# Weight slots in two interleaved DMAs each, with a cap of three such halves in flight

### What does this kernel compute?

```python
parts = jnp.split(h @ w_in, np.cumsum(IN_SIZES)[:-1].tolist(), axis=-1)   # w_in 1024 x 7424
...
yb = jnp.einsum('bsnc,ncd->bsnd', ys, w_branch)                           # 3 x 512 x 1024
return jnp.sum(g * yb, axis=2) @ w_out                                    # 1024 x 1024

def conv_ffn(h, w_up, conv_w, conv_b, w_down):
    z = h @ w_up                                                          # 1024 x 5632
    S = z.shape[1]
    zp = jnp.pad(z, ((0, 0), (CONV_W - 1, 0), (0, 0)))
    zc = conv_b
    for j in range(CONV_W):
        zc = zc + zp[:, j:j + S] * conv_w[j]
    a, u = jnp.split(zc, 2, axis=-1)
    return (jax.nn.silu(a) * u) @ w_down                                  # 2816 x 1024
```

### Which lines change?

A slot is transferred by two DMAs: one of the partitions 0, 2, 4, ... and one of 1, 3, 5, ..., 512 KB each. Each buffer has one semaphore for either half, and whoever waited for the slot waits for both. Before SyncE issues such a half, it waits until the half that it issued three before has landed. The other loads, and the second halves of slots 0 and 1, are not counted by this cap.

```diff
+CUTS = 2
+AHEAD = 3
...
-        raw_in = [sem(f"raw_in{i}") for i in range(RAWS + MORE_RAWS)]
+        raw_in = [[sem(f"raw_in{i}_{j}") for j in range(CUTS)] for i in range(RAWS + MORE_RAWS)]
...
         def landed(n):
 
-            return raw_in[RAW[n][0]], 16 * RAW[n][2]
+            return [(s, 16 * RAW[n][2]) for s in raw_in[RAW[n][0]]]
+
+        def arrived(eng, n):
+
+            for part in landed(n):
+                eng.wait_ge(*part)
...
+            def every(x, i):
+                return x[i:P:CUTS, :]
+
+            issued = []
 
             def slot(n):
...
-                sp.dma_start(raw[b][:, :], ws[n]).then_inc(raw_in[b], 16)
+                for i in range(CUTS):
+                    if len(issued) >= AHEAD:
+                        sp.wait_ge(*issued[-AHEAD])
+                    sp.dma_start(every(raw[b][:, :], i), every(ws[n], i)).then_inc(raw_in[b][i], 16)
+                    issued.append(landed(n)[i])
...
             def second_half(n):
-                sp.dma_start(raw[n][:, SLOT // 2:SLOT], ws[n][P // 2:P, :].rearrange("p (b c) -> (p b) c", b=2)
-                             ).then_inc(raw_in[n], 16)
+                for i in range(CUTS):
+                    sp.dma_start(every(raw[n][:, SLOT // 2:SLOT], i),
+                                 every(ws[n][P // 2:P, :].rearrange("p (b c) -> (p b) c", b=2), i)
+                                 ).then_inc(raw_in[n][i], 16)
...
-                    pe.wait_ge(*landed(M_OF[slot]))
+                    arrived(pe, M_OF[slot])
```

More of the change, by code:

```diff
@@ L880, in _ @@
                 for i in range(2):
-                    pe.wait_ge(*((EV[f"v_in{i}"], 16) if kind == "r" else landed(M_OF[f"vi{i}"])))
+                    if kind == "r":
+                        pe.wait_ge(EV[f"v_in{i}"], 16)
+                    else:
+                        arrived(pe, M_OF[f"vi{i}"])
                 for k in range(KD):
@@ L1025, in hi @@
                         continue
-                    act.wait_ge(*landed(m))
+                    arrived(act, m)
                     if PLACE[m][1] is not None:
@@ L1058, in _ @@
                 else:
-                    act.wait_ge(*landed(n))
+                    arrived(act, n)
                 if i < 3:
```

### What did one profiled run look like?

The page is one execution under the profiler, slowest core; times in us unless marked ns, Lnnn a source line. Parts: engine busy times, 40 slices in busy tenths (PEclk is TensorE's granted clock), DMA queues, the critical chain, the costliest instruction groups (busy, mean ns, idle before and its releaser), DMA issues.

```text
span 319.8 us, 10397 instructions; the slowest of 8 cores (312.2 to 319.8 us)
## 1 busy us (share of the span) xinstructions
PE 279.6 (87%) x4760; PEld 242.0 (76%) x4760; DVE 140.3 (44%) x380; ACT 101.7 (32%) x205; POOL 1.1 (0%) x5
## 2 busy tenths in 40 slices
PE   8999989778768988999998989997868788889993
PEld 3788878667668986999887989776868748486841
DVE  1565897609972603013079736253123322222221
ACT  3646965010118114310263333253123111111231
POOL 0010000000000000000000000000000000000000
PEclk9999999999798799999999999999777688688887
DMA  6999999999899991899717999999999999999401
GB/s 178 320 314 310 341 339 336 329 335 336 287 286 323 324 340 41 240 317 328 301 38 229 340 328 339 341 347 335 347 308 343 336 335 311 357 329 342 184 0 33
DMA packets 16488, 91.53 MB, mean 286 GB/s; under 512 B 1853, under 2 KB 4797, under 8 KB 6461
## 3 DMA queue, kind: packets, MB, share of 16 engines
q1 hardware_dynamic: 15997, 90.21, 84.9%
q10 hardware_dynamic: 448, 0.66, 0.8%
HBM read 90.60 MB, written 0.26 MB: 284 GB/s over the span
## 4 chain that ended last, share of the span: by engine, by line
PE 79%; issue 10%; DVE 7%; ACT 2%; ACTq 0%; DVEq 0%
PE ps L711 38%; PE ps L647 8%; PE ps L992 7%; PE ps L648 7%; PE ps L649 7%; PE ps L887 2%; PE ps L745 2%; DVE wL L1246 2%; DVE ang L1227 2%; PE ps L820 1%; ACT wH L1029 1%; DVE memL L1227 1%; PE ps L730 1%; PE ps L825 1%; DVE msq L1220 1%
## 5 line engine op out<-in xcount | busy, mean ns | idle before, releaser
L711 PE MATMUL ps<-x2T,raw 128*64 128x66 f32 x1408 | 54.5, 251 | 13.4 <-issue 11.4
L711 PEld LDWEIGHTS ps<-x2T,raw 128*64 128x64 f32 x1408 | 53.5, 165 | 16.4 <-issue 14.3
L711 PE MATMUL ps<-hT,raw 128*64 128x66 f32 x1344 | 47.6, 233 | 14.0 <-issue 14.0
L711 PEld LDWEIGHTS ps<-hT,raw 128*64 128x64 f32 x1344 | 45.4, 148 | 16.9 <-issue 16.4
L1227 DVE SCALAR_TENSOR_TENSOR cv<-ps,par,cv 128x64 f32<-128x64 f32 x88 | 18.9, 277 | 59.0 <-ACT cv L1013 58.6
L1013 ACT ACTIVATE cv<-ps,par 128x64 f32<-128x64 f32 x44 | 14.2, 403 | 63.8 <-PE ps L711 63.8
L992 PE MATMUL ps<-raw,act 128*64 128x512 f32 x88 | 24.6, 712 | 0.0
L1013 ACT ACT_TABLE_LOAD x14 | 18.0, 1283 | 10.8 <-PE ps L711 8.9
L647 PE MATMUL ps<-hH,wH 128*128 128x512 f32 x48 | 19.4, 405 | 0.0
L649 PE MATMUL ps<-hH,wL 128*128 128x512 f32 x48 | 19.0, 395 | 0.0
L648 PE MATMUL ps<-hL,wH 128*128 128x512 f32 x48 | 18.9, 395 | 0.0
(11 more groups left out here) (251 smaller groups left out, 448.4 us busy)
## 6 DMA issues: line engine op xcount, KB each, us to landing
raw<-ws SPq DMA_DIRECT2D x76, 1024.0 KB, 13.3
xtok<-xw SPq DMA_DIRECT2D x1, 2048.0 KB, 19.9
vr<-ws SPq DMA_DIRECT2D x2, 1024.0 KB, 9.5
xg<-xT SPq DMA_DIRECT2D x3, 512.0 KB, 10.8
raw<-ws SPq DMA_DIRECT2D x4, 256.0 KB, 7.6
raw<-ws SPq DMA_DIRECT2D x2, 512.0 KB, 11.1
memT<-memT SPq DMA_DIRECT2D x1, 1024.0 KB, 6.9
decay<-decay SPq DMA_DIRECT2D x1, 528.0 KB, 14.1
```

What stands on the lines that cost most here:

```text
L711: last = pe.matmul(ps[SW * s:SW * s + SW, G[name].bank, T * a:T * a + T], v[:, k, c:c + SW], x(kk), start=kk == 0 and a == 0, stop=kk == t ...
```

### What were the times without the change?

| what | value |
|---|---|
| median of the runs | 324.89 us |
| the profiled execution, its own time | 321.65 us |
| its span on the slowest core (core 7) | 319.8 us |
| spans of the eight cores | 312.2 to 319.8 us |
| mean granted clock, cores 0 to 3 and 4 to 7 | 0.958 and 0.933 |
| TensorE matmul, busy | 279.6 us, 87% of the span |
| VectorE, ScalarE, busy | 140.3 us and 101.7 us |
| moved by the DMA engines | 91.53 MB, mean 286 GB/s |
| DMA packets | 16,488, of which 1,853 under 512 B |

### What was predicted before the run?

The prediction took the stream of weight slots and TensorE's work on them to bound the kernel in turn; 324.9 + 0.3 (issues, restarts) - 0.3 (more even landings) = 324.9 us, forecast as 324.5 us, range 317 to 333.

### Did it help?

Change in run time: +5.1%.

The changed kernel takes 338.5 us, against 322.52 us for the kernel before on the same chip: a ratio of 1.051 (95% interval 1.046 to 1.056). Both times are medians of all executions, while each ratio in this document compares only the executions in which neither group of four cores (0 to 3, 4 to 7) was slowed by a lower clock, so it is not quite the quotient of two medians. The profiled execution has spans of 324.3 to 336.4 us (before: 312.2 to 319.8 us). TensorE's mean granted clock on core 7 was 0.948 of its 2.4 GHz, against 0.915 before, so the clock doesn't explain the loss; it gave some time back.

What follows compares the result with a forecast made beforehand.

Steps and rivals of the forecast that it cites:

- a DMA's start-up is covered: At each half's issue, two others, 3.2 us of work, stay queued, covering 2.1 us of start-up with 1.1 us to spare.
- The rival: Engines drift apart beyond 1.1 us and run dry: 0.1 us for each of 156 halves, about 340 us; slower by over 2%: 0.23.
- Both pauses stay: The stream's two pauses, SyncE waiting for a free buffer, 23.4 and 20.8 us, remain, since they end with a buffer.
- The idle time before the FFN's matmuls, 11.4 us, stays as it is: In the FFN, TensorE's 11.4 us of idle time before its matmuls was to remain unchanged.
- the first sentence of the prediction: Across the kernel, the stream of weight slots and TensorE's own work on them bound the time in turn.
- TensorE begins on a slot no sooner: At each slot, TensorE waits for both halves, so its start comes no earlier; no gain.
- the cut and its extra DMAs cost nothing that shows: In the stream, more issues and restarts were allowed 0.3 us, offset by 0.3 us for slots landing more evenly.
- the opposite rival: A short queue keeps engines and cores in step, raising the stream's rate 2 to 3%: 317 us; faster by over 2%: 0.22.

### Why was the prediction wrong?

The main cause, shown: at most three halves (half slots of 512 KB) in flight are too few to keep the 16 transfer engines busy. With the cap of three the stream of weights moved 265 to 298 GB/s from 180 to 300 us at a DMA share of 0.83 to 0.87, where it had moved 327 to 346 GB/s at 0.97 to 1.01, and the kernel took 338.5 us against 322.52 us. With the cap lifted and the cut into halves kept it moved 340 and 342 GB/s from 260 to 300 us and took 1.004 times the kernel before; with a cap of four, 330 to 335 GB/s and 0.985 times; with a cap of two, 217 GB/s and 421.82 us.

- **The step that failed** was that a DMA's start-up is covered. The prediction held that when SyncE issues a half, the two halves still in the queue are 3.2 us of work, that an almost idle DMA (the 64 KB output) needs 2.1 us, and that the engines therefore stay full with 1.1 us to spare. It forecast 324.5 us, with a range up to 333 us. The 3.2 us are an average over 16 engines that are not in step. SyncE's wait for a half ends with the last of its 16 increments, and the first came 1.6 us earlier (median on core 7; 1.5 and 1.7 us on cores 0 and 3), so the engine that is ahead has about 3.2 - 1.6 = 1.6 us of work left, less than the 2.1 us: it runs dry.
- The same can be worked out closer, as an estimate from the traces, which don't tell which engine moved a packet. A half is 64 packets of 8 KB, four for each engine, and a packet takes 0.31 us at the median: 1.2 us for an engine that is ahead. Two halves less its lead of 1.6 us leave 0.9 us of work. The first packet of a new half came 1.3 us after its issue (median of the 24 times that no packet of the stream was under way on core 7 in the kernel with a cap of two). With a cap of four, three halves less a lead of 1.3 us leave 2.4 us, enough; with a cap of two, one half less 1.1 us leaves 0.1 us. Measured are 13.3, 15.6 and 11.1 busy engines of 16 for caps of three, four and two. Said in landings: at the full rate three halves must land within 3 x 1.62 = 4.9 us, and with only two in flight a half already took 4.8 us, so next to nothing was to spare. With three it took 5.5 us, and the landings were 1.92 us apart in place of 1.62 us.
- The Trainium skill, "DMA: Bandwidth & Descriptors", section "Anatomy of one DMA — SWDGE (gpsimd) path", puts the fixed cost of one DMA on that path at about 2.0 us, most of it the receipt of the last write rather than set-up. The 64 KB output, which SyncE issues and not GpSimd, agrees in the sum with its 2.1 us, but not in the parts: on core 7 before the change 1.14 us passed from its issue to the first packet, and 0.34 us from the last packet of the four output DMAs to the last increment. The same page, in "Why a DMA increments its semaphore by 16 and not by 1", says that the engines of one DMA finish independently, and this case shows by how much: 1.0 to 2.8 us between the first and the last (medians by kernel, on cores 0, 3 and 7).
- **The rival was named, and its mechanism was right**: the engines drift apart by more than the time to spare and run dry, about 340 us. Its price was right by luck. It took 0.1 us for each of 156 halves, and that all of it would reach the end. There are 152 such halves, 149 of them under the cap, and the landings are 0.3 us further apart: some 45 us, an estimate. Up to the stream's last packet the transfer engines idled for 25.5 us before the change, 19.2 of them in two pauses from 120 to 180 us, and for 48.1 us after it. So much of the loss took the place of the pauses: the stream ended 27.1 us later (328.4 against 301.3 us). Of these, 10.5 us were work that lay landed at the end, and 16.6 us reached the span.
- **"Both pauses stay"** was wrong. The prediction took them for waits until a buffer comes free, 23.4 and 20.8 us. They were waits before the loads of two other matrices, behind which the slots stood, and both are gone, since a late stream comes to them when they are already over. With them went most of SyncE's 143.5 us of waits for the ring's buffers, 8.3 us of which are left. Had the pauses stayed, the same loss of rate would have moved the stream's end further.
- **"The idle time before the FFN's matmuls, 11.4 us, stays as it is"** was wrong: the idle time before the up products rose from 13.4 to 20.0 us. The 11.4 us were no waits for slots: each of them ended 1.1 to 1.6 us after a 16 KB packet of the queue that brings instructions, which points to TensorE waiting for its own program. This part fell to 6.8 us, and 11.3 us of waits for landings came. The down products, which had idled for 0.0 us, idled for 11.9 us, each time until 0.1 us after a landing. So the first sentence of the prediction, that the stream was one of two bounds, was too strong for the FFN: the transfer engines were full there (a share of 0.97 to 1.01), but no wait of TensorE was put down to a landing.
- **Not foreseen**: other loads that stand behind capped slots in SyncE's program are late too. The load of memT landed 7.0 us later and left TensorE waiting for 9.6 us, though it isn't capped itself. With the cap before the FFN alone the kernel took 330.78 us against 325.48 us, with this wait at 12.73 us; with the cap in the FFN alone it took 332.81 us, without this wait.
- **Not foreseen either**: the clock gave some of it back. From 240 to 300 us TensorE was busy for 42.2 us in place of 52.1 us and was granted 0.94 of 2.4 GHz in place of 0.77; the up products' matmuls took 48.8 us in place of 54.5 us.
- **Right**: TensorE begins on a slot no sooner, the cut and its extra DMAs cost nothing that shows (1.004, 0.996 to 1.012), and the opposite rival, a stream evened out by a short queue, was not seen with the cap of three. Whether the cap of four gains anything stays open (0.956 to 1.013).

### What carries over to other kernels?

Before capping the DMAs in flight, multiply: bytes in flight divided by the time to landing that the trace shows for such a DMA under load, to the last of its 16 increments, is the most that the stream can move. Take the time to landing from a queue no deeper than the one planned: here 4.8 us with two halves in flight, and the small idle DMA's 2.1 us was too short by more than half. Where the engines must stay full, compare what is left at the wait's end on the engine that is furthest ahead, not on average, with the start-up; here three halves (1.57 MB) lost a sixth of the rate, and four (2.10 MB) no time that shows. A cap on one stream also delays every other load that the same engine issues behind it, and a loss of stream time reaches the end only beyond the pauses and the landed work in hand, so look at both ends of the timeline before turning a rate into a time.

### What did the runs show of the hardware?

- The step is steep. From four halves in flight to three and two, the rate from 260 to 280 us goes from 335 to 291 and 217 GB/s, and the kernel from 323.85 to 338.5 and 421.82 us (the first and the last on a chip where the kernel before took 327.55 us, the second where it took 322.52 us; the last is one execution).
- Bytes in flight alone don't set the rate. Two whole slots and four halves are the same 2.10 MB, but the first leave one slot in the queue at an issue and the second three halves: 294 and 307 GB/s against 335 and 330 in the two stretches from 260 to 300 us, and 15.0 against 15.6 busy engines on core 7 from 180 to 300 us.
- Most 8 KB packets take the same 0.31 us before the change, after it and with the other caps (core 7, 180 to 300 us); the mean is 0.38 to 0.42 us, as a tenth of them take 0.59 us or more.
- The size of a DMA didn't matter while the queue was full: 512 KB halves moved 340 and 342 GB/s. The Trainium skill, "DMA: Bandwidth & Descriptors", section "Bandwidth", advises DMAs of at least 1 MiB for 75% of the peak; for a queue kept full, this case's traces show no such need. With a short queue it depends on what is held equal. With one slot's worth left at each issue, the larger ones lose less (304 GB/s for two whole slots from 200 to 220 us, 274 for three halves); with the same 2.10 MB in flight, the smaller ones do (331 GB/s for four halves in that stretch).
